# Every second x tile of the prologue is normed on GpSimd in place of VectorE

## The diff under test

Tiles with an odd number (1, 3, ..., 15) are normed by GpSimd, straight behind their factor; the even ones stay on VectorE. `xn` now counts the even tiles and a new semaphore `xng` the odd ones, and each wait is translated.

```diff
+        def wait_xn(e, n):
+            e.wait_ge(s["xn"], (n + 1) // 2)
+            if n >= 2:
+                e.wait_ge(s["xng"], n // 2)
+
+        def xn_tile(e, i):
+            r = x_rows(i)
+            if i >= 8:
+                e.wait_ge(s["xT_p"], i - 7)
+            e.tensor_scalar(out=xn8[i % 8][0:r, :], in0=xt[i][0:r, :], scalar1=xst[0:r, 32 + i:33 + i], scalar2=None,
+                            op0=ALU.mult)._wait_ge(s["xr_g"], 2 * i + 2).then_inc(s["xng" if i % 2 else "xn"])
...
                 if i >= 8:
-                    e.wait_ge(s["xn"], i - 7)
+                    e.wait_ge(s["xng" if i % 2 else "xn"], (i - 8) // 2 + 1)
...
# pool_pro, in the loop over the 17 tiles, behind the two operations of the factor
+                if i % 2:
+                    xn_tile(e, i)
...
# act_pro
-            e.wait_ge(s["xn"], 14)
+            wait_xn(e, 14)
...
# dve_pro
-            for i in range(4):
-                dve_pro_xn(e, i)
+            for i in range(0, 4, 2):
+                xn_tile(e, i)
...
-                for i in range(4 * g + 4, 4 * g + 8 if g < 3 else 4 * g + 5):
-                    dve_pro_xn(e, i)
+                for i in range(4 * g + 4, 4 * g + 8 if g < 3 else 4 * g + 5, 2):
+                    xn_tile(e, i)
...
# pe_pro_xT
-            e.wait_ge(s["xn"], i + 1)
+            e.wait_ge(s["xng" if i % 2 else "xn"], i // 2 + 1)
...
# sp_h (counts 10 and 16) and pool_h (count 17)
-            e.wait_ge(s["xn"], 10)
+            wait_xn(e, 10)
```

More of the change, by code:

```diff
@@ L128, in build_nc @@
         sems("ld_x0 ld_x1 ld_x2 ld_x3 ld_x4 ld_x5 ld_x6 ld_x7")
-        sems("consts setup_v setup_p lb silu ada_p mod_v xsq_a xr_g xn xT_p hT_v bmo_g")
+        sems("xng consts setup_v setup_p lb silu ada_p mod_v xsq_a xr_g xn xT_p hT_v bmo_g")
         def x_rows(i):
             return 128 if i < 16 else 64
+        def wait_xn(e, n):
[8 more added lines that the diff above has]
+                            op0=ALU.mult)._wait_ge(s["xr_g"], 2 * i + 2).then_inc(s["xng" if i % 2 else "xn"])
         def sp_pro(e):
@@ L208, in act_pro @@
             act_h_gates(e, 4)
[L210 to L215, removed]
         def dve_pro_hT(e, g):
@@ L438, in sp_h @@
         def sp_h(e):
-            e.wait_ge(s["xn"], 10)
+            wait_xn(e, 10)
             sp_g_in(e)
-            e.wait_ge(s["xn"], 16)
+            wait_xn(e, 16)
             e.dma_start(out=Sin, in_=sh[:, 0].rearrange("b k v -> k b v")).then_inc(s["ld_Sin"], 16)
@@ L503, in pool_h @@
         def pool_h(e):
-            e.wait_ge(s["xn"], 17)
+            wait_xn(e, 17)
             pool_g(e)
```

## The computation

```python
def _rms(x, g):
    xf = x.astype(F32)
    y = xf * lax.rsqrt(jnp.mean(xf * xf, -1, keepdims=True) + EPS)
    return (y * g.astype(F32)).astype(x.dtype)

mod = jnp.dot(jax.nn.silu(c), w_ada) + b_ada
shift, scale, gate = jnp.split(mod, 3, axis=-1)
h = _rms(x, norm_g) * (1 + scale[:, None]) + shift[:, None]
proj = jnp.dot(h, w_in) + b_in
...
# HGRN2 (8 heads) and mLSTM (4 heads) on proj, both gated, then
out = x + gate[:, None] * jnp.dot(mix, w_out)
# and a last _rms(out, final_g); the states are outputs too
```

## The kernel as it stood

| | |
|---|---|
| time, median of 3 runs | 957.1 us (956.41 to 957.33) |
| the profiled execution | 959.54 us, with a span of 958.0 us on its slowest core |
| spans of the 8 cores | 951.7 to 958.0 us |
| TensorE matmul busy | 823.8 us (86%) |
| VectorE busy | 611.9 us (64%) |
| ScalarE busy | 516.9 us (54%) |
| GpSimd busy | 260.6 us (27%) |

### Its profile

How to read it: one execution, slowest core, us unless ns; L and a number is a source line. 1 busy time by engine, 2 the same in 40 slices (tenths; PEclk the granted TensorE clock), 3 DMA queues, 4 the chain that set the end, 5 groups by cost and what they waited for, 6 DMA issues and landing times.

```text
span 958.0 us, 21206 instructions; the slowest of 8 cores (951.7 to 958.0 us)
## 1 busy us (share of the span) xinstructions
PE 823.8 (86%) x6699; PEld 488.0 (51%) x6699; DVE 611.9 (64%) x1299; ACT 516.9 (54%) x1008; POOL 260.6 (27%) x407
## 2 busy tenths in 40 slices
PE   1288998989899999888898899879997999799996
PEld 1234666555655656564555455545554565444442
DVE  4175577766767677764677567765776467666555
ACT  2267758585968778465456355535553455222221
POOL 2161020313141313413434304342333334201000
PEclk9989999989999999899999999999999999899998
DMA  8996433435373554524445233433353466745442
GB/s 163 225 229 116 73 48 90 97 85 111 88 163 99 122 93 111 147 72 114 112 120 125 84 100 110 121 102 85 97 129 125 87 135 144 187 154 189 141 159 104
DMA packets 80599, 116.39 MB, mean 121 GB/s; under 512 B 5554, under 2 KB 63454, under 8 KB 78832
## 3 DMA queue, kind: packets, MB, share of 16 engines
q1 hardware_dynamic: 68528, 88.29, 30.5%
q0 software_dynamic: 10816, 26.24, 17.9%
q10 hardware_dynamic: 1152, 0.52, 0.2%
HBM read 105.46 MB, written 35.81 MB: 147 GB/s over the span
## 4 chain that ended last, share of the span: by engine, by line
PE 60%; DVE 14%; issue 10%; ACT 7%; DMA 4%; POOL 3%; DVEq 0%; SPq 0%; ACTq 0%; POOLq 0%
DMA arena<-xp 4%; PE bD L2309 3%; PE bA L2309 3%; PE bC L546 3%; PE bA L546 3%; PE bB L2309 3%; PE bC L2309 3%; PE bD L1566 3%; PE bB L546 3%; PE bB L1566 2%; PE bD L546 2%; PE bA L1566 2%; DVE mixT L922 2%; PE bC L1566 2%; DVE arena L998 2%
## 5 line engine op out<-in xcount | busy, mean ns | idle before, releaser
L2003 DVE SCALAR_TENSOR_TENSOR arena<-arena,gbc,bUT 128x514 f32<-128x514 f32 x60 | 44.9, 748 | 57.5 <-PE bUT L1659 57.1
L2015 DVE SCALAR_TENSOR_TENSOR arena<-arena,gbc,bUT 128x512 f32<-128x512 f32 x64 | 47.5, 743 | 43.6 <-PE bUT L1681 43.3
L492 POOL TENSOR_TENSOR arena<-arena 64x1024 bf16<-64x1024 bf16 x8 | 15.1, 1886 | 186.4 <-DVE arena L1026 186.4
L1867 ACT ACTIVATE arena<-arena 128x256 bf16<-128x256 f32 x64 | 26.8, 418 | 69.5 <-DVE arena L2008 68.9
L1552 POOL TENSOR_TENSOR arena<-arena 128x4 f32<-128x4 f32 (+1 forms) x20 | 18.8, 941 | 131.6 <-DVE arena L2069 131.6
L1522 POOL TENSOR_TENSOR mixT<-arena 128x512 bf16<-128x512 f32 (+1 forms) x40 | 38.6, 986 | 57.5 <-DVE arena L2230 57.5
L998 DVE SCALAR_TENSOR_TENSOR arena<-arena,bUT 128x128 f32<-128x128 f32 x120 | 41.6, 347 | 17.6 <-PE bUT L596 7.1
L811 ACT ACTIVATE arena<-arena 128x128 bf16<-128x128 f32 x128 | 44.7, 396 | 10.7 <-DVE arena L998 7.9
L546 PE MATMUL bA<-hT,wbuf 128*128 128x512 bf16 (+1 forms) x200 | 44.8, 362 | 6.5 <-DVE hT L220 2.5
L546 PE MATMUL bC<-hT,wbuf 128*128 128x512 bf16 (+1 forms) x216 | 46.0, 350 | 4.0 <-DVE hT L220 1.6
L500 POOL TENSOR_TENSOR arena<-arena 128x2048 f32<-128x2048 f32 (+1 forms) x10 | 29.2, 2919 | 73.1 <-DVE arena L1048 73.1
(11 more groups left out here) (507 smaller groups left out, 2215.8 us busy)
## 6 DMA issues: line engine op xcount, KB each, us to landing
arena<-sC SPq DMA_DIRECT2D x64, 256.0 KB, 2.9
oCs<-arena SPq DMA_DIRECT2D x64, 256.0 KB, 3.1
mixT<-rsd SPq DMA_DIRECT2D x8, 1056.0 KB, 8.5
wbuf<-xp SPq DMA_DIRECT2D x16, 512.0 KB, 4.2
wbuf<-w_h POOLq DMA_DIRECT2D x12, 512.0 KB, 8.2
ohs<-arena SPq DMA_DIRECT2D x6, 1024.0 KB, 5.1
arena<-xp SPq DMA_DIRECT2D x10, 512.0 KB, 12.0
hT<-w_out POOLq DMA_DIRECT2D x8, 512.0 KB, 8.8
```

What stands on the lines that cost most here:

```text
L2003: e.scalar_tensor_tensor(out=Cst, in0=Cst, scalar=gbc[:, 4 * (j - 1) + i, hm:hm + 1], in1=U, op0=ALU.mult, op1=ALU.add)._wait_ge(s["mU_p"] ...
L2015: e.scalar_tensor_tensor(out=Cin[r % 3], in0=Cin[r % 3], scalar=gbc[:, 16 + b, hm:hm + 1], in1=bUT.rearrange("p (a b) -> p a b", a=2)[:, : ...
```

## A guess before measuring

The prediction took the prologue's chain of waits, first 83 us, as what the change acts on. It summed +0.5 and +0.5 (tiles 3, 7) and +0.9 (tile 11) to +1.9 us: 957.1 to 959.0 us, range 957.3 to 961.6 us.

## Measured

Change in run time: +1.2%.

| | before | after |
|---|---|---|
| time | 957.22 us (956.41 to 958.33) | 968.5 us: 957.22 x 1.0118 |
| ratio | 1 | 1.0118, 95% interval 1.0106 to 1.013 |
| profiled execution, span of its slowest core | 959.54, 958.0 us | 970.97, 969.3 us |
| mean span of the 8 cores in it | 954.6 us | 964.6 us |
| GpSimd busy | 260.6 us | 281.8 us |

The change makes the kernel 11.3 us slower (10.1 to 12.4 us). The ratio compares undisturbed runs; the median of all six runs of the changed kernel, with two in which one die ran at a lower clock, is 970.03 us.

A forecast was written before the change was run, and what follows sets the result against it.

The forecast's parts named there:

- tiles 3 and 7 stand on the chain of waits: Prologue, first 83 us: of the tiles moved, exactly these two were put on the chain, costing +1.0 us together.
- VectorE's norming is hidden elsewhere: Prologue, between and behind tiles 3 and 7: TensorE's matmuls and transposes carry the chain, so halving VectorE's norming wins nothing.
- the price of the norm: One tile's norm on GpSimd: estimated 1.24 us from a cast of half the elements, 1.89 us as upper bound.
- +0.5 us for each of the two: Tiles 3 and 7: extra time of each norm on GpSimd against 0.75 us on VectorE, +1.0 us together.
- the term for tile 11: Third group of tiles: norm of tile 9 ahead of tile 11's factor, slower norm of 11 behind it, +0.9 us.
- the prediction's own sum: Tile 11: about 1.7 us later, less some 0.8 us of matmul lateness or slack, taken as +0.9 us.
- tiles 13 and 15 should be ready in time: Last group of four in the prologue: these norms on GpSimd would add no delay.
- The way to the other side: Prologue: VectorE stops holding GpSimd up, factors of tiles 10 to 15 come earlier, some 1 us sooner, 956.1 us; called unlikely.
- the delay lasts to the end: After the prologue: TensorE is 86% busy and nothing waits for a fixed moment, so the +1.9 us should stay.

## Review

### Why the prediction was wrong

TensorE transposes the 17 tiles of x in groups of four. The main cause: a norm of 128x1024 takes 2.86 us on GpSimd and 0.75 us on VectorE, and GpSimd makes the factors of all tiles with the same in-order program. For tiles 0 to 7 TensorE waits for the norm itself and loses 2.6 and 2.5 us; for tiles 8 to 15 the norms put off the factors and each other, TensorE waits for the last norm of each group again, and 3.5 and 2.1 us are lost. The kernel became 11.3 us slower, where 1.9 us were forecast; 968.5 us lies far above the range of 957.3 to 961.6 us. (All stage times here are means over the eight cores.)

- That tiles 3 and 7 stand on the chain of waits, so that a longer norm of theirs costs its full length, and that VectorE's norming is hidden elsewhere, was right. With only tiles 3, 7, 11 and 15 on GpSimd the kernel lost 6.2 us; with only 1, 5, 9 and 13, four norms of the same length, it was within the noise of the kernel before (ratio 1.0008, 0.9994 to 1.0022).
- The first step that failed is the price of the norm, put at 1.24 us by twice a cast of half the elements (0.618 us), with a tensor-tensor's 1.89 us as a bound. It measured 2.86 us; no row of before had this form on GpSimd, and the bound was none. The term "+0.5 us for each of the two" was +2.1 us each. Another 0.4 us came on top of each: for tile 3 in idle time of VectorE ahead of its first write of `hT` (0.60 us for 0.18 us, cause open), for tile 7 in its transposes, as the last part below says. The same product written as a tensor-tensor took 1.89 us, and the kernel lost 5.2 instead of 11.3 us. The Trainium skill, GPSIMD Engine Reference, section 3.1, measures about 2.6 cycles per element for a tensor-tensor and calls this the floor of two inputs. At its 1.2 GHz that gives 2.2 us for 1024 elements (estimate); the trace has 1.89 us, and its tensor-scalar, with one tensor as input, is slower still.
- The second is the term for tile 11, +0.9 us: the norm of tile 9 ahead of its factor, its own norm behind it. The order on GpSimd was seen, but summed with 1.24 us for a norm. The third group, tiles 8 to 11, lost 3.5 us, and TensorE waited 2.81 us for the norm of tile 11 where it had not waited before. With the measured price the prediction's own sum gives 2.86 + 2.1 - 0.8 = 4.2 us (estimate), less the 1.9 us by which the addition for tile 11 became shorter.
- The third is "tiles 13 and 15 should be ready in time". Tile 13 was; its norm stood ahead of the factors of 14 and 15, and for tile 15 TensorE waited 2.22 us. The fourth group lost 2.1 us. GpSimd was busy for 24.7 of the 26 us between 56 and 82 us, where it had 15.0 us before: it set the pace, and TensorE waited. No sum of GpSimd's work in this stretch had been made: the norms of the five odd tiles from 7 to 15 at 2.86 us are 14.3 us, against the 11.0 us that were free, or 14.7 us once the two additions that took 2.07 and 2.06 us before are back at 0.2 us. So they just fit, with nothing left for a factor that is wanted at once. With VectorE norming every tile and GpSimd doing its eight as well, into unused space, the kernel still lost 7.1 us: 0.3 us over the first two groups, 7.6 us over the last two. There no norm of GpSimd's was waited for by TensorE: the queue ahead of the factors is enough for such a loss, with some 2 us of contention that this run adds.
- The way to the other side, by which factors come sooner once VectorE's norms no longer hold them up, did occur as a mechanism: the slow addition for the factor of tile 11 fell from 2.07 to 0.20 us. It was outweighed, since the norm of tile 9, 3.09 us, stands ahead of it. The Trainium skill, SBUF — State Buffer, section "Who interferes with whom", says that VectorE, in a mode that uses two ports, and GpSimd take turns at one shared pair of ports, and that the one that comes second waits for the whole instruction. The traces agree in part: GpSimd's addition took 2.07 us beside three norms of VectorE in a row, and its norm 3.41 us instead of 2.85 us when VectorE normed at the same moment. But a norm of VectorE that began 1.2 us into one of GpSimd's took 0.74 us, and GpSimd's 2.85 us, with only tiles 1, 5, 9 and 13 on GpSimd: there neither waited.
- That the delay lasts to the end was right: 10.1 us at the sample tile, 10.1 us in the mean span.

What stays open: why the tensor-scalar takes 2.86 us on GpSimd where the tensor-tensor takes 1.89 us (other types or an immediate in place of the factor weren't tried), how the losses of tiles 8 to 15 divide between the waits for the norms themselves and the queue ahead of the factors, and why VectorE idles 0.4 us longer ahead of its first write of `hT`.

### What to carry to other kernels

Before work moves to another engine, price it by a row of the same operation on that engine, or leave the bound open: a neighbouring form was off by 1.5 times, a scaled cast by 2.3 times. Then add up the target engine's program over the stretch in question, small operations and issues of loads included, and compare it with the time at hand; an engine that is 27% busy over the whole kernel had 11 free us of 26 where it mattered. And keep the producer of small values that everybody waits for free of long operations, or at least give it the tiles that nobody waits for: four norms on GpSimd cost 0.8 us, within the noise, as the second tile of each group and 6.2 us as the last.

### What the runs showed of the hardware that was not expected

- GpSimd: the tensor-scalar by a column of factors, 128x1024 from f32 to bf16, 2.86 us; the tensor-tensor with the factor broadcast, same shape and types, 1.89 us, the same as with f32 output (1.894 us).
- VectorE and GpSimd starting the same norm at the same moment: VectorE 0.75 us in single cases, GpSimd 3.40 us instead of 2.85 us. The holding up goes both ways: with only the last tile of each group on GpSimd, three norms that VectorE began 0.55 us into one of GpSimd's took 3.20 us in place of 2.07 us, and GpSimd's 3.21 us:

```profile
73.05 3.21 POOL L152 TENSOR_SCALAR arena<-arena 128x1024 bf16<-128x1024 f32 x1
73.60 3.20 DVE L152 TENSOR_SCALAR arena<-arena 128x1024 bf16<-128x1024 f32 x3
```

- The slow factor is not tied to one of its two operations: the addition took 2.07 us before, the power 2.41 us with the last tiles on GpSimd.
- After waiting 4.41 us for GpSimd's norm of tile 7, TensorE's eight transposes took 1.02 us on the chain (0.37 + 0.21 + 0.44); before, behind a wait of 2.26 us, 0.62 us. The granted clock of these stretches was 0.50 (1.2 GHz) and 1.00 (2.4 GHz). Before (core 1), then after (core 4), the third number from the end being the granted clock:

```profile
56.75:57.40 0.65, 0.61 (x8) 0.43 (x8) 0.00 (x0) 0.65 (x2) 0.65 (x2) 1.00 0.93 334
```

```profile
59.92:60.95 1.03, 1.01 (x8) 0.74 (x8) 0.00 (x0) 0.97 (x2) 0.95 (x3) 0.50 0.21 32
```
